# Transfers of the convolution's output product: issued by SyncE in slot order instead of by ScalarE

## What was changed

The load of the next block's weights (and, for every eighth block, of `y_blk`) and the store of the finished block leave ScalarE's program and enter SyncE's. SyncE passes the slots in order: behind each branch slot it waits for that block's copy (`t_kept`), issues the load of the next block, and then the store of this one (before, the store of block i was issued behind the copy of block i+1). Its passes stand between the query loads and output stores that SyncE has already. At the start SyncE waits for `yT` (`y_stored`) and loads `y_blk` and the first weights ahead of the values; ScalarE's wait for `y_stored` now stands behind its first two exps. The last waits for the stores move to SyncE too.

```diff
@@ SyncE @@
+                def load_branch(i):
+                    if i % 8 == 0:
+                        sp.dma_start(y_blk[:], c.yT[:, (i // 8) * 512:(i // 8) * 512 + 512].rearrange("(k p) t -> p k t", p=P)).then_inc(y_loaded, 16)
+                    sp.dma_start(wc_blk[:], c.inp["w_conv_out"][0][:, (i % 8) * P:(i % 8 + 1) * P].rearrange("(k p) f -> p k f", p=P)).then_inc(wc_loaded, 16)
+
+                def pass_branch(g):
+                    if g in BRANCH_AT:
+                        i = BRANCH_AT[g]
+                        sp.wait_ge(t_kept, at.kept[at.turns["c", i]])
+                        if i + 1 < 32:
+                            load_branch(i + 1)
+                        sp.dma_start(c.aT[(i % 8) * P:(i % 8 + 1) * P, (i // 8) * 512:(i // 8) * 512 + 512], conv_b[:, i % 2]).then_inc(conv_stored[i % 2], 16)
+
+                sp.wait_ge(c.y_stored, 16 * len(PARTS))
+                load_branch(0)
                 for i, (first, last) in enumerate(V_CUTS):
                     sp.dma_start(v_tok[:, first:last, :], ...).then_inc(v_loaded[i], 16)
+                pass_branch(0)
                 for t in range(NT):
+                    for g in range(4 * t + 1, 4 * t + 4):
+                        pass_branch(g)
                     if t + 2 < NT:
                         load_q(t + 2)
                     for j in range(2, len(SEEK)):
                         if DOTS_FROM[j // 2] + 4 * (j % 2) == 4 * t + 8:
                             load_qi(j)
+                    pass_branch(4 * t + 4)
                     sp.wait_ge(t_kept, at.kept[at.turns["o", t]])
                     ...                      # four stores of oT
+                for i in range(2):
+                    sp.wait_ge(conv_stored[i], 16 * 16)
@@ ScalarE @@
                 def keep_branch(i):
                     n = at.turns["c", i]
                     if i >= 2:
                         act.wait_ge(conv_stored[i % 2], 16 * (i // 2))
                     act.wait_ge(t_full, n + 1)
                     nc.scalar.copy(conv_b[:, i % 2], ps_t[n % 3][:]).then_inc(t_kept, 1)
-                    load_branch(i + 1)
-                    store_branch(i - 1)
-
-                act.wait_ge(c.y_stored, 16 * len(PARTS))
-                load_branch(0)
+
                 exp(0, 0)
                 exp(0, 1)
+                act.wait_ge(c.y_stored, 16 * len(PARTS))
                 ...
-                store_branch(31)
                 keep_raw(NT - 1)
                 keep_out(NT - 1)
-                for i in range(2):
-                    act.wait_ge(conv_stored[i], 16 * 16)
```

More of the change, by code:

```diff
@@ L1566, in count_y @@
                                          accum_out=count[:, j % 4, r:r + 1]).then_inc(counted[1], 1)
[L1568 to L1577, removed]
                 def keep_branch(i):
```

## The program it belongs to

```python
h = x @ w_in + b_in                      # u, q, k, v, index q/k/w, gates
y = silu(layer_norm(causal_depthwise_conv(u, width=31)))      # (2048, 512)
y_conv = y @ w_conv_out                                       # (2048, 1024)
idx = top_k(sum_h(w * relu(q_idx . k_idx)), 256)              # per query
y_attn = softmax(q . k[idx]) @ v[idx] @ w_attn_out
x = layer_norm(ALPHA * x + (g_conv * y_conv + g_attn * y_attn) @ w_out)
...                                      # then mixture of experts, layer norm
```

## The kernel as it stood

| | |
|---|---|
| measured | 2869.94 us (2868.2 to 2875.86) |
| profiled execution | 2875.77 us, span 2874.1 us |
| granted TensorE clock, mean | 0.965 |
| TensorE busy | 2651.4 us (92%) |
| VectorE busy | 1994.4 us (69%) |
| ScalarE busy | 1543.4 us (54%) |
| GpSimd busy | 820.1 us (29%) |
| copies of the product into `conv_b` (L1584) | 32, median 586 ns, from 984.0 to 1422.4 us |
| stores of `conv_b` (L1577), issue | 32, median 517 ns, the last at 1696.0 us |

### Its profile

One profiled execution on the slowest core, in us unless ns is written; L12 is line 12 of the kernel. 1 busy time (PEld: TensorE's weight loads), 2 busy tenths in 40 slices (PEclk: granted clock), 3 DMA queues, 4 the chain that ended last, 5 costly groups with the idle time before them and its releaser, 6 DMA issues. The chain is left out here.

```text
span 2874.1 us, 46825 instructions
## 1 busy us (share of the span) xinstructions
PE 2651.4 (92%) x16259; PEld 1763.1 (61%) x16260; DVE 1994.4 (69%) x3025; ACT 1543.4 (54%) x2600; POOL 820.1 (29%) x1046
## 2 busy tenths in 40 slices
PE   8999999999999899988878887999999599999988
PEld 6767888979999545555455655455555445454533
DVE  5977933867993487777776636564453689999948
ACT  2135887834776457867858656411010055566536
POOL 3422333323333102302313312112330133333325
PEclk9999999999999999999999999999999699999999
DMA  3312433223443422201100327744551398888757
GB/s 118 118 50 69 153 91 106 77 55 91 139 137 121 137 78 80 87 8 45 41 8 13 110 84 242 231 152 151 192 170 63 140 357 335 331 304 325 284 207 284
DMA packets 241678, 415.59 MB, mean 145 GB/s; under 512 B 31236, under 2 KB 156940, under 8 KB 232538
## 3 DMA queue, kind: packets, MB, share of 16 engines
q1 hardware_dynamic: 176978, 252.38, 26.6%
q0 software_dynamic: 26112, 85.89, 8.8%
q10 hardware_dynamic: 38416, 75.08, 7.1%
HBM read 319.93 MB, written 97.44 MB: 145 GB/s over the span
## 5 line engine op out<-in xcount | busy, mean ns | idle before, releaser
L557 PE MATMUL p_ps_acc<-p_x_hi,p_w_hi 128*128 128x352 f32 (+2 forms) x1480 | 526.9, 356 | 1.8 <-DVE p_x_lo L861 1.7
L557 PE MATMUL p_ps_acc<-p_x_lo,p_w_hi 128*128 128x352 f32 (+2 forms) x1480 | 518.1, 350 | 0.0
L557 PE MATMUL p_ps_acc<-p_x_hi,p_w_lo 128*128 128x352 f32 (+2 forms) x1480 | 517.9, 350 | 0.0
L902 DVE SCALAR_TENSOR_TENSOR g_shared<-g_late,p_taps,g_shared 128x1024 f32<-128x1024 f32 x360 | 435.2, 1236 | 8.5
L557 PEld LDWEIGHTS p_ps_acc<-p_x_hi,p_w_hi 128*128 128x128 f32 (+1 forms) x1480 | 275.9, 186 | 50.2 <-issue 21.1
L3399 PE MATMUL e_ps_G<-g_late,e_xT 128*32 128x512 f32 x1312 | 301.8, 599 | 0.0
L3399 PE MATMUL e_ps_G<-l_wgu,e_xT 128*32 x656 | 298.3, 601 | 2.6 <-ACT e_xT L3463 1.5
L3399 PE MATMUL e_ps_G<-g_shared,e_xT 128*32 128x512 f32 x656 | 298.8, 600 | 0.3
L557 PEld LDWEIGHTS p_ps_acc<-p_x_lo,p_w_hi 128*128 128x128 f32 (+1 forms) x1480 | 276.1, 187 | 26.6 <-issue 0.5
L557 PEld LDWEIGHTS p_ps_acc<-p_x_hi,p_w_lo 128*128 128x128 f32 (+1 forms) x1480 | 275.6, 186 | 27.0
L480 POOL CAST p_w_hi<-g_late 128x1024 fp32r<-128x1024 f32 x74 | 97.8, 1322 | 597.6 <-PE p_ps_acc L557 579.0
(11 more groups left out here) (633 smaller groups left out, 5566.9 us busy)
## 6 DMA issues: line engine op xcount, KB each, us to landing
g_late<-in_w_in_dram SPq DMA_DIRECT2D x72, 512.0 KB, 4.3
l_wgu<-in_w_gate_dram SPq DMA_DIRECT2D x32, 1024.0 KB
l_wgu<-in_w_up_dram SPq DMA_DIRECT2D x32, 1024.0 KB
l_wd<-in_w_down_dram SPq DMA_DIRECT2D x30, 1024.0 KB
yb<-e_y ACTq DMA_DIRECT2D x41, 512.0 KB
featT<-p_stage ACTq DMA_DIRECT2D x28, 528.0 KB
featT<-p_stage ACTq DMA_DIRECT2D x28, 512.0 KB
g_late<-featT SPq DMA_DIRECT2D x54, 256.0 KB, 3.4
```

The costliest lines, as they stand in the source:

```text
L557: m = nc.tensor.matmul(bank(n, tb)[0:rows, 0:width], wp[:, slot, k, 0:rows], xp[:, k, at], start=(k == 0 and i == 0), stop=(k == KD - 1 an ...
L902: ch.mark(nc.vector.scalar_tensor_tensor(dst, src, wt, dst, ALU.mult, ALU.add))
```

## Measured

The kernel now needs 0.80% more time.

With the change the kernel took 2892.34 us (median of 10 runs, 2881.86 to 2904.40) against 2870.47 us (median of 10, 2866.95 to 2875.86): ratio 1.0080, 95% interval 1.0059 to 1.0101. It is slower by about 22 us. Its runs scatter more widely (22.5 us against 8.9), but that is no mark of the change: executions of the kernel before on two other occasions scattered by 25 us (2866.97 to 2891.99 and 2866.29 to 2891.24).

A forecast was written before the change was run, and what follows sets the result against it. The prediction took TensorE to set the pace in the slots with the 32 convolution products. +3 us for later loads, less about 1.5 us, gave +1.5 us: 2871.5 us, range 2863 to 2881.

The forecast's parts named there:

- Issues taken from ScalarE gain close to nothing: In the convolution product slots, taking 68 issues, about 30 us, from ScalarE's queue gains close to 0, at most 2 us.
- Five loads, 0.6 us later, cost 3 us: At the five weight loads TensorE already waited for (6.0 us), issuing after the copy's end costs 3 us.
- a few: Weight loads once issued ahead of the copy, now about 2.4 us later; they add some, no size given.
- The stated way to "slower", 0.6 us in each of 31 loads, 19 us: If the 4.9 us are used up, 31 later loads cost TensorE +19 us, 2889 us; slower by over 0.3%: 0.23.
- SyncE's own work does not collide much: In SyncE's queue, its four stores of attention output take 2.5 us and end before the product's copy.
- The values are in time behind 1.25 MB: At the start, values stand behind 1.25 MB but are needed only at 983.87, 16 us after their issue.

## Looking back

### Why the kernel became slower, and where the forecast failed

**The cause.** The weights of the convolution's output product have one buffer, so the load of the next block cannot start before this block's product is done, and the next product waits for it. The change made that load wait for one thing more, ScalarE's copy of the product. ScalarE's queue had issued the load ahead of its own copy. The timeline of the kernel before, at block 20:

```profile
1172.68 0.38 ACTq L1572 DMA_DIRECT2D q_wc_blk<-in_w_conv_out_dram  x1
...
1174.35 0.56 ACT L1584 COPY q_conv_b<-q_ps_t 128x512 f32<-128x512 f32 x1
...
1177.14 3.63 PE L1488 MATMUL q_ps_t<-g_late,q_wc_blk 128*128 128x512 f32 x8
```

The copy stands in the program in front of the load, yet it starts 1.67 us after the load's issue: it was still in line behind a counting pass. The load had waited only for the product of block 20, which the queue waits for ahead of the copy and which ended 0.1 us before the issue. The Trainium skill, "Perfetto Trace Analysis", section "DVE / Act Engine Instruction (TENSOR_ADD, Activation, etc)", says that the sequencer pushes such an instruction into a wait queue and is then free for the next one. The trace agrees, with these 1.67 us. SyncE can follow the copy only by the semaphore that it sends when it has finished. The timeline of the kernel after, one block:

```profile
1194.67 0.60 ACT L1594 COPY q_conv_b<-q_ps_t 128x512 f32<-128x512 f32 x1
1195.30 0.38 SPq L1388 DMA_DIRECT2D q_wc_blk<-in_w_conv_out_dram  x1
...
1198.70 3.67 PE L1509 MATMUL q_ps_t<-g_late,q_wc_blk 128*128 128x512 f32 x8 [1.22 <-DMA q_wc_blk<-in_w_conv_out_dram]
...
1203.28 0.56 ACT L1594 COPY q_conv_b<-q_ps_t 128x512 f32<-128x512 f32 x1
```

This is a closed loop: copy 0.6 us, load 3.4 us from issue to product, product and the line in front of the copy 4.6 us, 8.6 us in all. Over blocks 17 to 22 a block takes 8.77 us (1159.43 to 1203.28, by five), where it took 8.12 us before (1150.14 to 1190.74). ScalarE, whose counting passes and exps hold the copy back, had been outside this loop; the change tied it in.

The 18.3 us of the stage are 11.1 us of idle time and 7.2 us in which TensorE is busy longer for the same matmuls, at a lower granted clock.

**The proof.** With the loads alone given back to ScalarE the attention stage took 732.5 us, against 728.3 before and 746.6 with the change; with the stores alone given back, 746.2. With all transfers left with SyncE and the load released by the product instead of the copy, it took 735.3; with two weight buffers and the copy as the trigger, 729.6. Issuing the load another 0.4 us later, behind the store, took 753.1. The times of whole executions agree: 1.0014, 1.0021 and 1.0012 times the kernel before where the load was early again, 1.0053, 1.0080 and 1.0099 where it was late.

**"Issues taken from ScalarE gain close to nothing": right.** ScalarE's arithmetic did not stand still for them, and with all 68 issues gone, but a second weight buffer against the late load, the stage took 729.6 us against 728.3: nothing was gained. The Trainium skill, "DMA: Bandwidth & Descriptors", section "Issuing engines are not separate DMA queues", says that spreading issues over engines saves only the sequencer's time; this fits, and here that time was hidden.

**"Five loads, 0.6 us later, cost 3 us": the step that failed.** This term, with "a few" loads that come 2.4 us later, was all that the forecast charged for the late load, and it came to +1.5 us in sum; by the medians the kernel lost about 22 us, and in its profiled execution the attention stage was 18.3 us longer. The forecast had seen both cases, 0.6 and about 2.4 us, and the 4.9 us between a load's issue and its need, but priced the first case at the five waits that were on the list and called the late ones "a few". Two sizes were not read. First, how long the load needs: in six of the eight places where the kernel after waited for weights alone, TensorE started the product 3.2 to 3.5 us after the load's issue, in the other two after 4.2 and 4.5. So in the early blocks 4.9 us less 0.6 leaves 4.3, which was enough: the copies of the first eight products come at most 0.3 us later than before, the last of them 0.15. Second, how many loads are of the late kind: the loads of blocks 9, 13 to 16, 18 to 28, 30 and 31 had been issued 1.9 to 2.8 us ahead of the copy's end, and in ten of these 18 the product started only 3.2 to 4.5 us after the issue. Most of the loss lies there: the listed wait for weights rose from 6.0 to 20.8 us, and the last copy of the product came 16.5 us later.

**The stated way to "slower", 0.6 us in each of 31 loads, 19 us:** near in size, wrong in kind. No early block lost anything; the later ones lost in lumps of up to 4 us. The largest is that of block 16, whose load has 1 MB of `y_blk` in front. The timeline of the kernel after:

```profile
1136.60 0.36 SPq L1387 DMA_DIRECT2D g_late<-yT  x1
...
1143.07 5.37 PE L1509 MATMUL q_ps_t<-g_late,q_wc_blk 128*128 128x512 f32 x8 [3.87 <-DMA q_wc_blk<-in_w_conv_out_dram]
```

TensorE waits 3.87 us here (1.19 before), and the product then takes 5.37 us instead of 3.67. The granted clock of the stretches around it (same columns as the stages above) shows why a wait costs more than itself:

```profile
1136.00:1144.00 8.00, 4.05 (x26) 2.44 (x23) 5.93 (x10) 7.47 (x15) 2.06 (x7) 1.00 0.75 229
1144.00:1152.00 8.00, 8.00 (x45) 4.20 (x44) 1.16 (x3) 1.29 (x3) 1.36 (x4) 0.79 0.18 58
1152.00:1160.00 8.00, 7.92 (x52) 4.43 (x50) 5.36 (x9) 7.93 (x14) 2.35 (x7) 1.00 0.16 41
```

After 8 us in which TensorE was busy for 4.05, the mean granted clock was 0.79 (part of the stretch at 1.2 instead of 2.4 GHz), and then full again; before the change the same three stretches were at 1.00. The forecast had no term for this. Over the stage TensorE's busy time was 639.8 to 641.5 us in the kernel before and in the three whose load was early again, and 647.0 to 649.6 us in the three with a late load.

**"SyncE's own work does not collide much": right in size.** With SyncE's load released by the product, the stage was still 7.0 us longer than before, and one load stood behind four output stores of 2.56 us and cost a wait of 4.41 us. (2.5 of the 7.0 us came from a stretch at a low granted clock, before any wait for weights.) In the change itself the copy's end was nearly always the later event: the load went out 0.02 to 0.03 us after it.

**"The values are in time behind 1.25 MB": right.** The first copy of the product was 10.4 us behind the first exp, 10.1 before, and by the eighth this delay had shrunk to 0.15 us.

**What stays open.** In the profiled execution only 9.7 us of the 18.3 us were left at the end. Part of this fits the clock, which behind the attention stage was higher than in the profile before (0.99 against 0.95 from 2000 to 2170 us); the rest is not explained. The profiles of the two other kernels with a late load kept their loss to the end: with the stores back with ScalarE the span was 23.1 us longer than before, with the store ahead of the load 28.2. The runs with the change range from 2882 us at a mean clock of 0.965 to 2904 us at 0.956, so from run to run the time and the clock move together by as much as the change costs. That a late load brings the clock down within the stage is shown only by its going along with it, in one execution of each kernel.

### What to carry to other kernels

Before a transfer moves to another engine's queue, ask what released it in the old one: an issue that stands behind a computation in a program may run ahead of it, while another engine can only wait for its end. Release a load by the event that frees its buffer, here the end of the product, not by the event behind it that happens to have a semaphore. For a single buffer, put the distance from issue to need beside the time that the load takes; the places where the engine already waits give that time, and the places where it does not wait yet show how many waits a later issue will add.

### What the runs showed of the hardware

- A load of 256 KB in pieces of 512 bytes let the product that waited for it start 3.2 to 3.5 us after the load's issue in six of eight cases, 4.2 and 4.5 in the others. With 1 MB issued in front of it in the same queue it was about 6 us after its own issue (1137.00 to 1143.07).
- A 256 KB store in the same queue delayed such a load little: at three blocks the product started 2.96 us on average after the load's issue with the store in ScalarE's queue, 3.25 with the store right behind the load in SyncE's, and 3.39 with it 0.4 us in front there.
- ScalarE's queue issued transfers up to 2.8 us ahead of the end of the copy in front of them.
- TensorE needed 647.0 us instead of 639.8 for the same 4604 matmuls of the stage when more waits lay between them, at a mean granted clock of 0.95 instead of 0.96.
